# The mLSTM heads in another order: state update behind the numerator, the next head's scores ahead of the norm

## The diff under test

The scores of head h + 1 are issued by TensorE behind the update of head h; the update comes straight behind the numerator and alternates between banks 4 and 5; the mean square goes to bank 5. Both modulation quarters of a head now stand behind the update, one on each side of the mean square. VectorE makes the decays of head h + 1 ahead of draining the update of head h, and finishes the scores of head h + 1 ahead of the norm of head h. ScalarE takes the next head's exponentials ahead of the root. GpSimd stores a head's state once its update is drained, and no longer once its norm is done.

```diff
--- before.py
+++ after.py
@@ -549,7 +549,7 @@
                                 ("gates_stored1", 16), ("g_mul", 2), ("gates_applied", 2)):
                 pool.sem_inc(S(name), count)
             def store_c(h):
-                pool.wait_ge(S("c_new"), h + 1)
+                pool.wait_ge(S("upd_used"), (h + 1) * NS)
                 pool.dma_start(T["c_s"][h], cring[:, h % 2]).then_inc(S(f"c_stored{h % 2}"), 16)
                 pool.dma_start(T["c_p"][h], c_out[:, h % 2]).then_inc(S(f"cp_stored{h % 2}"), 16)
 
@@ -752,15 +752,19 @@
                     mm = turn(ps[u % 4][0:w, j * P:(j + 1) * P], src)
                 mm.then_inc(S("turn_ready"), 1)
             pe.wait_ge(S("turn_done"), 9)
-            for h in range(BH):
-                if h >= 1:
-                    pe.wait_ge(S("ms_root"), h)
+
+            def scores(h):
+
                 matmul(ps[0][:, 0:TP], qk[:, BH + h, 0:P], qk[:, h, 0:TP])
                 matmul(ps[0][:, TP:TP + P], qk[:, BH + h, P:TP], qk[:, h, P:TP])
                 matmul(ps[0][0:SM, TP + P:DW], qk[:, BH + h, TP:N], qk[:, h, TP:N]).then_inc(S("qk_ready"), 1)
-                ada_more(1)
+
+            scores(0)
+            for h in range(BH):
                 pe.wait_ge(S("s_ready"), h + 1)
                 pe.wait_ge(S(f"c_landed{h % 2}"), 16 * (h // 2 + 1))
+                if h:
+                    pe.wait_ge(S("num_used"), h)
                 for half in range(3):
                     def vt(b, rows=P):
                         if half == 2:
@@ -779,25 +783,30 @@
                     else:
                         mm = matmul(out[:, TP:N], ones, qw[:, 1, :], False, True)
                 mm.then_inc(S("num_ready"), 1)
-                ada_more(1)
-                pe.wait_ge(S("hsq_ready"), h + 1)
-                pe.wait_ge(S("num_used"), h + 1)
-                for i in range(2):
-                    mm = matmul(ps[0][:, 0:N], ones, hsq[:, i, :], i == 0, i == 1)
-                mm.then_inc(S("ms_ready"), 1)
 
                 pe.wait_ge(S("kwm_ready"), h + 1)
+                if h:
+                    pe.wait_ge(S("ms_root"), h)
+                    pe.wait_ge(S("upd_used"), h * NS)
                 for u in range(NS):
-                    if u >= 3 or h > 0:
-                        pe.wait_ge(S("upd_used"), h * NS + u - 2)
-                    out = ps[1 + u % 3][:, 0:DV + 1]
+                    if u >= 2:
+                        pe.wait_ge(S("upd_used"), h * NS + u - 1)
+                    out = ps[4 + u % 2][:, 0:DV + 1]
                     if u < NB:
                         mm = matmul(out, kwm[:, u, :], vtok_s[:, h, :])
                     else:
                         matmul(out, ktok[:, 0, h, :], vtok[:, 0, h, :], True, False)
                         mm = matmul(out, ktok[:, 1, h, :], vtok[:, 1, h, :], False, True)
                     mm.then_inc(S("upd_ready"), 1)
-                pe.wait_ge(S("upd_used"), (h + 1) * NS)
+                if h + 1 < BH:
+                    scores(h + 1)
+                ada_more(1)
+                pe.wait_ge(S("hsq_ready"), h + 1)
+                pe.wait_ge(S("upd_used"), h * NS + NS - 1)
+                for i in range(2):
+                    mm = matmul(ps[5][:, 0:N], ones, hsq[:, i, :], i == 0, i == 1)
+                mm.then_inc(S("ms_ready"), 1)
+                ada_more(1)
 
 
             ada_more(1)
@@ -1337,16 +1346,22 @@
             for u in range(2 * BH):
                 act.wait_ge(S("bc_ready"), u + 1)
                 copy(bc[:, u // BH, u % BH, :], ps[2 + u % 2][:, 0:N]).then_inc(S("bc_done"), 1)
-            for h in range(BH):
-                ada_more(1)
+            def decays(h):
+
                 act.wait_ge(S("d_ready"), h + 1)
                 activate(dd[:, 0, 0:TP + P], dd[:, 0, 0:TP + P], ACT.Exp, scale=-1.0)
                 activate(dd[0:SM, 0, TP + P:DW], dd[0:SM, 0, TP + P:DW], ACT.Exp, scale=-1.0).then_inc(S("d_exp"), 1)
-                ada_more(1)
+
+            decays(0)
+            for h in range(BH):
                 act.wait_ge(S("num_used"), h + 1)
                 activate(hsq, hh, ACT.Square).then_inc(S("hsq_ready"), 1)
+                if h + 1 < BH:
+                    decays(h + 1)
+                ada_more(1)
                 act.wait_ge(S("ms_ready"), h + 1)
-                root(rec[:, 1, :], ps[0][:, 0:N], 1.0 / DV, eps).then_inc(S("ms_root"), 1)
+                root(rec[:, 1, :], ps[5][:, 0:N], 1.0 / DV, eps).then_inc(S("ms_root"), 1)
+                ada_more(1)
 
 
             ada_more(1)
@@ -1660,9 +1675,9 @@
             dve.wait_ge(S("bc_done"), 2 * BH)
             incl, sincl = cst1("incl"), cst1("sincl", rows=SM)
             n0 = aux("n0", BH, NB)
-            for h in range(BH):
-                if h:
-                    dve.wait_ge(S("c_new"), h)
+
+            def decays(h):
+
                 mx = bc[:, 0, h, :]
                 ts(dd[:, 0, 0:TP], mx[:, 0:TP], colg[:, 0, 0, h:h + 1], 0.0, ALU.subtract, ALU.max)
                 ts(dd[:, 0, TP:TP + P], mx[:, P:TP], colg[:, 1, 0, h:h + 1], 0.0, ALU.subtract, ALU.max)
@@ -1679,18 +1697,26 @@
                 dve.wait_ge(S("qk_ready"), h + 1)
                 tt(dd[:, 1, 0:TP + P], ps[0][:, 0:TP + P], dd[:, 0, 0:TP + P], ALU.mult)
                 tt(dd[0:SM, 1, TP + P:DW], ps[0][0:SM, TP + P:DW], dd[0:SM, 0, TP + P:DW], ALU.mult).then_inc(S("s_ready"), 1)
+
+            decays(0)
+            scores(0)
+            for h in range(BH):
                 dve.wait_ge(S("num_ready"), h + 1)
+                if h:
+                    dve.wait_ge(S("c_new"), h)
                 link(stt(out=rec[:, 0, :], in0=ps[3][:, 0:N], scalar=-1.0, in1=bc[:, 1, h, :], op0=ALU.mult, op1=ALU.max))
                 link(tt(rec[:, 0, :], ps[3][:, 0:N], rec[:, 0, :], ALU.max))
                 link(dve.reciprocal(rec[:, 0, :], rec[:, 0, :]))
                 tt(hh[:, 0, :], ps[1][:, 0:N], rec[:, 0, :], ALU.mult)
                 tt(hh[:, 1, :], ps[2][:, 0:N], rec[:, 0, :], ALU.mult).then_inc(S("num_used"), 1)
+                if h + 1 < BH:
+                    decays(h + 1)
 
                 if h >= 2:
                     dve.wait_ge(S(f"cp_stored{h % 2}"), 16)
                 for u in range(NS):
                     dve.wait_ge(S("upd_ready"), h * NS + u + 1)
-                    out = ps[1 + u % 3]
+                    out = ps[4 + u % 2]
                     if u < NB:
                         dC = wib[:, h, u * TS + 3:u * TS + 4]
                         c_u = cring[:, h % 2, u, :]
@@ -1701,7 +1727,8 @@
                         dve.tensor_copy(n_out[:, h, 0:1], out[:, DV:DV + 1])
                         ins = dve.tensor_copy(c_out[:, h % 2, :], out[:, 0:DV])
                     ins.then_inc(S("upd_used"), 1)
-                dve.wait_ge(S("upd_used"), (h + 1) * NS)
+                if h + 1 < BH:
+                    scores(h + 1)
                 dve.wait_ge(S("num_used"), h + 1)
                 dve.wait_ge(S("ms_root"), h + 1)
                 link(dve.reciprocal(rec[:, 1, :], rec[:, 1, :]))
```

## The program it belongs to

```python
S = jnp.einsum('bhtd,bhsd->bhts', qc, kc) * jnp.exp(logD - m_t[..., None])
w_inter = jnp.exp(inter - m_t)
num = S @ vc + w_inter[..., None] * jnp.einsum('bhtd,bhdv->bhtv', qc, C)
den = jnp.sum(S, axis=-1) + w_inter * jnp.einsum('bhtd,bhd->bht', qc, n)
h = num / jnp.maximum(jnp.abs(den), jnp.exp(-m_t))[..., None]
...
C_new = dC[..., None, None] * C + jnp.einsum('bhs,bhsd,bhsv->bhdv', ws, kc, vc)
n_new = dC[..., None] * n + jnp.einsum('bhs,bhsd->bhd', ws, kc)
...
h = h * lax.rsqrt(jnp.mean(h * h, axis=-1, keepdims=True) + NORM_EPS)
h = h.reshape(bsz, t_len, MIX_B) * p['b_norm_g'] * jax.nn.sigmoid(o)
```

```python
mod = (jax.nn.silu(c) @ p['w_ada'] + p['b_ada'])[:, None, :]
```

## Where the time went without the edit

| what | value |
|---|---|
| median of 3 runs | 3099.91 us (3097.11 to 3103.96) |
| the profiled execution | 3092.3 us, span 3090.5 us |
| mean granted TensorE clock | 0.938 |
| TensorE busy | 2778.7 us, 90% |
| VectorE busy | 1275.7 us, 41% |
| ScalarE busy | 988.4 us, 32% |
| GpSimd busy | 1741.7 us, 56% |
| mean DMA rate | 176 GB/s |

### Its profile

One profiled execution on the slowest core, in us unless ns is written; L12 is line 12 of the kernel. 1 busy time (PEld: TensorE's weight loads), 2 busy tenths in 40 slices (PEclk: granted clock), 3 DMA queues, 4 the chain that ended last, 5 costly groups with the idle time before them and its releaser, 6 DMA issues.

```text
span 3090.5 us, 57072 instructions
## 1 busy us (share of the span) xinstructions
PE 2778.7 (90%) x22999; PEld 2568.8 (83%) x22999; DVE 1275.7 (41%) x2183; ACT 988.4 (32%) x1350; POOL 1741.7 (56%) x719
## 2 busy tenths in 40 slices
PE   5689999958875979998999999899999899889997
PEld 1389996526653979998999899899999899889997
DVE  0350664464226640995788713200131201352233
ACT  1243432131102333444444333233333233223323
POOL 0167771002211757688455577677777677777774
PEclk9699997779986989999999999999999999999999
DMA  9534446966661434344444444455444454444442
GB/s 355 224 141 163 163 163 233 325 218 241 236 244 78 151 122 163 123 163 149 143 168 172 150 164 159 149 186 187 165 156 166 170 186 180 164 152 165 152 164 99
DMA packets 153351, 544.47 MB, mean 176 GB/s; under 512 B 9080, under 2 KB 22024, under 8 KB 124168
## 3 DMA queue, kind: packets, MB, share of 16 engines
q1 hardware_dynamic: 136384, 505.18, 46.0%
q10 hardware_dynamic: 14680, 20.41, 1.9%
q0 software_dynamic: 2160, 17.03, 1.3%
HBM read 518.74 MB, written 23.84 MB: 176 GB/s over the span
## 4 chain that ended last, share of the span: by engine, by line
issue 32%; POOL 28%; PE 25%; DVE 8%; DMA 5%; ACT 1%; POOLq 0%; SPq 0%; ACTq 0%; DVEq 0%
POOL ring_lo L561 28%; PE bank L627 25%; DMA kept<-in_w_ada 4%; DVE staged L1580 1%; DMA kept<-in_w_adaf 1%; DVE staged L1865 1%; DVE staged L1525 1%; DVE staged L1854 0%; ACT hi_front L1183 0%; DVE staged L1736 0%; ACT staged L1183 0%; DMA out_n_all<-staged 0%; DVE staged L1539 0%; POOLq L560 0%; DVE staged L1985 0%
## 5 line engine op out<-in xcount | busy, mean ns | idle before, releaser
L561 POOL TENSOR_TENSOR ring_lo<-kept,hi_peer 128x1024 fp32r<-128x1024 f32 x576 | 1444.4, 2530 | 623.8 <-ACT hi_peer L1183 623.8
L1183 ACT ACTIVATE hi_peer<-kept 128x1024 fp32r<-128x1024 f32 x576 | 578.9, 1053 | 1231.3 <-PE bank L627 1231.1
L627 PE MATMUL bank<-h_hi,ring_lo 128*128 128x288 f32 x3104 | 917.0, 295 | 0.0
L627 PE MATMUL bank<-h_hi,hi_peer 128*128 128x288 f32 x2304 | 690.3, 300 | 36.9 <-DVE staged L1865 15.9
L627 PE MATMUL bank<-h_lo,hi_peer 128*128 128x288 f32 x2304 | 684.1, 297 | 0.0
L627 PE MATMUL bank<-act_hi,hi_peer 128*128 128x288 f32 x2048 | 616.3, 301 | 41.0 <-POOL ring_lo L561 16.0
L627 PE MATMUL bank<-act_lo,hi_peer 128*128 128x288 f32 x2048 | 609.9, 298 | 0.0
L627 PE MATMUL bank<-act_hi,ring_lo 128*128 128x288 f32 x2048 | 609.7, 298 | 0.0
L627 PEld LDWEIGHTS bank<-h_hi,ring_lo 128*128 128x128 f32 x3104 | 589.2, 190 | 0.0
L627 PEld LDWEIGHTS bank<-h_hi,hi_peer 128*128 128x128 f32 x2304 | 436.4, 189 | 40.2 <-issue 35.7
L627 PE MATMUL bank<-staged 64*64 64x64 f32 (+10 forms) x5472 | 371.6, 268 | 91.6 <-issue 20.0
(11 more groups left out here) (186 smaller groups left out, 2442.5 us busy)
## 6 DMA issues: line engine op xcount, KB each, us to landing
kept<-in_peer_u SPq DMA_DIRECT2D x128, 1024.0 KB, 4.8
kept<-in_peer_v SPq DMA_DIRECT2D x128, 1024.0 KB, 5.6
kept<-in_w_ada SPq DMA_DIRECT2D x96, 1024.0 KB, 8.8
kept<-in_w_in SPq DMA_DIRECT2D x50, 1024.0 KB, 4.7
kept<-in_w_adaf SPq DMA_DIRECT2D x32, 1024.0 KB, 8.8
kept<-in_w_out SPq DMA_DIRECT2D x16, 1024.0 KB, 4.8
kept<-in_w_q SPq DMA_DIRECT2D x16, 1024.0 KB, 4.7
gates_spill<-staged ACTq DMA_DIRECT2D x32, 432.0 KB, 2.7
```

What stands on the lines that cost most here:

```text
L561: pool.tensor_tensor(ring_lo[:, n % RING_SLOTS, cols], ring[n % RING_SLOTS][:, cols], hi_slot(n)[:, cols].bitcast(F32), ALU.subtract).then ...
L627: return pe.matmul(out, lhsT, rhs, start=start, stop=stop)
L1183: return act.activation(out, in_, ACT.Copy)
```

## A guess before measuring

It took TensorE as the busy engine in the heads, the weight stream close behind. Per head 4 + 3.5 - 1.3 - 1.65 = 4.5 us, 18 us over four heads, passed on in full: 3118 us, range 3101 to 3136 us.

## On the chip

Slower: a run takes 1.8% more time than it did.

The changed kernel took 3158.46 us (median of 4 runs, 3149.83 to 3161.41) against 3098.51 us for the kernel before (3096.22 to 3103.96) in the same comparison: a ratio of 1.0183 with a 95% interval of 1.0164 to 1.0202, so about 57 us slower. The prediction was 3118 us with a range up to 3136 us. The direction was right and the size was not: the loss is some three times the 18 us of the sum.

The account below looks back on a forecast made before the run.

Parts of the forecast that it names:

- the 18 us of the sum: Four heads: predicted net loss of 4.5 us per head, 18 us over all four.
- both of these waits: Each head: TensorE waits 4 us for VectorE behind the numerator; the second quarter's weights cost 3 to 4 us more.
- VectorE's norm and decays were already hidden: Heads: little of VectorE's work shows as TensorE idle time, so moving it wins at most 1.3 us a head.
- a loss in the heads passes to the end in full: Behind the heads: serial stages follow, so the 18 us is passed on in full.
- The wait for VectorE behind the numerator: Update, after two products: TensorE waits for hh (3.8 us) and the next decays, 4 us a head without filler.
- The second quarter: Behind the update: 4.2 MB take 10.5 us; ends about 15 us after the first's start, products want 12 us.
- a wait of 1.65 us in each of the four heads: Head 1's existing DMA wait for a quarter's weights, subtracted as 1.65 us per head in the sum.
- the one for a faster outcome: Heads: granted clock, 0.84 in head 1, stays near full, giving about 3092 us; faster by over 0.2%: 0.07.
- 4.5 us for a head: Each head: net loss, 4 + 3.5 - 1.3 - 1.65 = 4.5 us.

## Looking back

### Why the prediction had the direction right and the size wrong

The main cause is the place of the two modulation quarters, not the order of the heads. A quarter is four tiles of weights that TensorE multiplies between the pieces of a head. The change put both of a head's quarters behind the state update, so that the four weight slots, which hold exactly one quarter, had to be refilled while TensorE stood in front of them, and so that nothing filled TensorE's wait for VectorE behind the numerator. With one quarter moved back between numerator and update, and all the rest of the change kept, the kernel took 3105.2 us, 1.0012 of the kernel before (0.9997 to 1.0028), against 1.0183 with the change as it is. With the kernel before as it was and only its two quarters put together, it took 3178.0 us, 1.0262 of before.

The prediction named both of these waits, and that gave it the direction. That VectorE's norm and decays were already hidden, and could win 1.3 us a head at most, held: the reordering with the quarters apart gains nothing that can be measured. That a loss in the heads passes to the end in full held too: the stretch grew by 70 us, the profiled span by 68 us.

The wait for VectorE behind the numerator, priced at 4 us a head, was sized nearly rightly: 3.3 us in three heads and 2.4 us in the last, 12.3 us in all. What follows it was not in the sum. The rest of the update went at 0.96 us a sample instead of 0.52 us. Most of that is the clock, which was 0.51 in that part of head 1: in the kernel before with only its quarters put together, the update kept its three banks and went at 0.85 us a sample at a clock of 0.50. The two banks are the smaller part, 0.1 us a sample there, and 0.18 us at a clock of 1.00 (0.70 us a product with one quarter moved back, against 0.52 us).

The second quarter, priced to end 15 us after the start of the first, ended 21.9 us after it in head 1. This is a mis-sized term: the sum counted its 4.2 MB alone and mentioned the state's store and load without adding them. (By its own figures, 1.4 us until the first slot is free, 10.5 us of loading and 1.4 us for the last tile, it should even have said 13 us.) In that window of 21.9 us the weight queue moved 5.7 MB and the state queue 2.2 MB, at 364 GB/s together, and the DMA engines were busy throughout. The Trainium skill, "Perfetto Trace Analysis", section "Roofline", says that a core working alone can pull more than its share of 358 GB/s and is bounded by its DMA engines at about 435 GB/s. The trace agrees, with slices (4.25 us each) of 383 to 411 GB/s while the ring refilled. Waits for weights rose from 1.9 to 29.1 us over the stretch. The sum took them the other way: it subtracted a wait of 1.65 us in each of the four heads, 6.6 us in all, where the kernel before had 1.9 us of them and the changed kernel gave none back.

The step that failed outright is the clock. The sum took the busy time of TensorE as given, so it priced a change of the clock at nothing, and the only sentence that spoke of the clock, the one for a faster outcome, had it stay near full. It fell, from 0.76 to 0.61 over the stretch, and the same 712 records were busy for 175.6 us instead of 139.7 us, which is 36 us. Not all of those 36 us are lost, since a slow tile of the second quarter hides behind the load of the next, but numerators and updates have nothing to hide behind: in head 1 the numerator took 13.8 us, and 10.6 us before. In the runs the clock went down where the waits went up. Putting the quarters together in the old order brought it to 0.59, and reducing both waits in the new order (both quarters behind the numerator, half of the weight bytes loaded) brought it back to 0.74 and the time to 3104.6 us, 1.0034 of before. It does not follow the waits alone: with one quarter moved back, TensorE waited 12.0 us in the stretch, hardly more than the 10.7 us of before, and the clock of that trace was still 0.68. Why it was is open. The Trainium skill, "TensorE: Matmul & The Clock Gate", section "HAM oscillation — how this bites in real kernels", describes this pattern: groups of matmuls with waits for DMA between them, each group starting at the lower clock again. The trace agrees for the second quarter of head 1: behind waits of 3.2 and 4.1 us its tiles took 1.93 us each, where the first quarter had run at a clock of 1.00. The numerator right behind it had 0.50 throughout (1.2 GHz of 2.4 GHz), and so had the first two products of the update; the update behind the wait of 3.3 us had 0.51, so there the clock was low ahead of the wait already.

For head 1 the pieces add up. The numerator, update, next scores, mean square and two quarters took 29.7 us before and 50.2 us after, 20.5 us more: 9.4 us for the two quarters and the mean square between them (21.9 us, against 7.2 + 4.1 + 1.2 us before), 3.3 us for VectorE, 5.1 us for the update with the next scores (11.2 us against 6.1 us) and 3.2 us for the numerator, less 0.6 us of a wait for VectorE that went. The prediction had 4.5 us for a head. The split between the two waits is not sharp, since each lowers the clock for the other: filling only the hole behind the numerator left 1.0096, halving only the bytes left 1.0103, and either gives back about half.

What stays open besides is the small remainder, about 4 us with the quarters apart. The two banks could make all of it: 0.1 to 0.18 us for each of seven products in four heads is 3 to 5 us, an estimate from the figures above. A run of the new order with three banks was not made.

### What to carry to other kernels

Filler work that streams its own operands has a rhythm of its own: count the slots of its ring in units of filler, and leave about one refill time (all traffic of that time, state loads and stores included) between two units. When a reordering moves work between engines, list where every piece of filler lands, since here the pieces that nobody meant to change decided the time. Price each new wait of TensorE twice, once for itself and once for the busy time behind it at the lower clock.

### What the runs showed of the hardware that was not expected

A long busy stretch does not by itself bring the clock back. With the first quarter taken away from in front of it, the numerator of head 0 ran at 0.52 with TensorE busy for 13.67 of 14.00 us, where the kernel before ran it at 0.82 in 8.9 us. Before:

```profile
501.60:510.50 8.90, 8.90 (x56) 7.92 (x52) 0.00 (x0) 0.60 (x1) 0.00 (x0) 0.82 1.05 394
```

and after:

```profile
500.00:514.00 14.00, 13.67 (x52) 12.27 (x52) 0.27 (x2) 0.00 (x0) 0.00 (x0) 0.52 0.00 1
...
550.80:564.60 13.80, 13.80 (x56) 12.34 (x52) 0.00 (x0) 0.00 (x0) 0.00 (x0) 0.50 0.56 207
```

The second row is the numerator of head 1, busy without a gap at 0.50.

Halving the bytes of the loads about halved the waits for weights, from 29.1 to 15.8 us, but the largest single one stayed at 3.8 us (4.1 us with full loads). Each load begins only when its slot comes free, and a half tile still landed 6.0 us after its issue, a full one 9.2 us (medians).
